# A gated delta-rule stage written as a pipeline over four tiles, with its triangular inverse accumulated in PSUM

**Trace summary.** How to read it: one execution, slowest core, us unless ns; L and a number is a source line. 1 busy time by engine, 2 the same in 40 slices (tenths; PEclk the granted TensorE clock), 3 DMA queues, 4 the chain that set the end, 5 groups by cost and what they waited for, 6 DMA issues and landing times. The chain is left out here.

```text
span 3800.5 us, 68666 instructions
## 1 busy us (share of the span) xinstructions
PE 3421.6 (90%) x26967; PEld 3062.5 (81%) x26967; DVE 2279.5 (60%) x4091; ACT 1344.4 (35%) x2437; POOL 223.4 (6%) x386
## 2 busy tenths in 40 slices
PE   7999999796877778698769789999999999999997
PEld 7999999665776667465548689899899899899895
DVE  2655556665555565676458756476476476475595
ACT  1433444361111111365324334344344344344353
POOL 0000000021000000100013300000000000000000
PEclk9999999897878898899889889999999999999999
DMA  6677756712010100301856564445545455454463
GB/s 213 174 216 227 235 152 191 213 63 50 23 32 24 33 23 17 106 12 42 288 161 220 184 192 134 152 125 167 166 127 153 154 157 163 129 162 147 136 201 124
DMA packets 706405, 521.55 MB, mean 137 GB/s; under 512 B 64648, under 2 KB 650615, under 8 KB 706043
## 3 DMA queue, kind: packets, MB, share of 16 engines
q1 hardware_dynamic: 659400, 429.25, 37.8%
q0 software_dynamic: 26576, 70.12, 5.3%
q10 hardware_dynamic: 20128, 17.83, 1.5%
HBM read 432.11 MB, written 86.05 MB: 136 GB/s over the span
## 5 line engine op out<-in xcount | busy, mean ns | idle before, releaser
L1219 PE MATMUL ps_gate_up<-h2T_group_high,w_gate_up_high 128*128 128x384 f32 (+1 forms) x2112 | 689.3, 326 | 22.6 <-DVE w_gate_up_low L1315 16.2
L1220 PE MATMUL ps_gate_up<-h2T_group_low,w_gate_up_high 128*128 128x384 f32 (+1 forms) x2112 | 688.2, 326 | 0.0
L1221 PE MATMUL ps_gate_up<-h2T_group_high,w_gate_up_low 128*128 128x384 f32 (+1 forms) x2112 | 688.2, 326 | 0.0
L1219 PEld LDWEIGHTS ps_gate_up<-h2T_group_high,w_gate_up_high 128*128 128x128 f32 x2112 | 398.5, 189 | 25.3 <-issue 25.3
L1220 PEld LDWEIGHTS ps_gate_up<-h2T_group_low,w_gate_up_high 128*128 128x128 f32 x2112 | 398.6, 189 | 0.0
L1221 PEld LDWEIGHTS ps_gate_up<-h2T_group_high,w_gate_up_low 128*128 128x128 f32 x2112 | 398.4, 189 | 0.0
L1315 DVE TENSOR_TENSOR w_gate_up_low<-w_gate_up,w_gate_up_high 128x1024 fp32r<-128x1024 f32 x264 | 322.1, 1221 | 62.1 <-ACT w_gate_up_high L1253 51.8
L1321 DVE TENSOR_TENSOR w_down_low<-w_down_ring,w_down_high 128x512 fp32r<-128x512 f32 x264 | 182.2, 692 | 290.6 <-ACT w_down_high L1259 290.4
L1253 ACT ACTIVATE w_gate_up_high<-w_gate_up 128x1024 fp32r<-128x1024 f32 x264 | 279.3, 1058 | 160.2 <-PE ps_gate_up L1221 137.3
L1259 ACT ACTIVATE w_down_high<-w_down_ring 128x512 fp32r<-128x512 f32 x264 | 166.0, 631 | 331.3 <-PE ps_down L1231 170.9
L433 PE MATMUL ps_feature<-hT_high,w_in_high 128*128 128x384 f32 (+1 forms) x816 | 272.0, 333 | 10.1 <-DVE hT_low L607 8.4
(11 more groups left out here) (435 smaller groups left out, 6649.4 us busy)
## 6 DMA issues: line engine op xcount, KB each, us to landing
w_gate_up<-in_w_gate SPq DMA_DIRECT2D x132, 512.0 KB, 3.6
w_gate_up<-in_w_up SPq DMA_DIRECT2D x132, 512.0 KB, 3.7
w_down_ring<-in_w_down SPq DMA_DIRECT2D x264, 256.0 KB, 2.7
w_in_ring<-in_w_in SPq DMA_DIRECT2D x84, 512.0 KB, 4.2
w_ada_ring<-in_w_ada SPq DMA_DIRECT2D x48, 512.0 KB, 5.1
s_ck_rows<-in_cache_c_k SPq DMA_DIRECT2D x32, 512.0 KB, 7.8
s_cv_rows<-in_cache_c_v SPq DMA_DIRECT2D x32, 512.0 KB, 7.5
d_convT<-scratch_convT SPq DMA_DIRECT2D x17, 576.0 KB, 4.3
```

Of the source, the lines that this page charges most:

```text
L1219: pe.matmul(out, w_high, h_high, start=(k == 0), stop=False)
L1220: pe.matmul(out, w_high, h_low, start=False, stop=False)
L1221: last = pe.matmul(out, w_low, h_high, start=False, stop=(k == DC - 1))
```

**Starting point.**

- time, median of 3 runs: 3812.28 us (3802.59 to 3815.49)
- time of the profiled execution: 3802.31 us
- its span: 3800.5 us
- busy over the span: PE, DVE, ACT, POOL: 90%, 60%, 35%, 6%
- mean granted clock of TensorE: 0.944
- this stage: from 865.45 us to 1535.1 us of the span

**Computes.**

```python
kb = k * beta
lower = jnp.where(strict, jnp.einsum("...id,...jd->...ij", kb, k) * decay, 0.0)
rhs = jnp.concatenate([v * beta, kb * jnp.exp(gc)[..., None]], -1)
sol = lax.linalg.triangular_solve(lower + jnp.eye(chunk, dtype=F32), rhs,
                                  left_side=True, lower=True, unit_diagonal=True)
u, w = sol[..., :dv], sol[..., dv:]
intra = jnp.where(causal, jnp.einsum("...id,...jd->...ij", q, k) * decay, 0.0)

def step(s, inp):
    q_i, k_i, u_i, w_i, gc_i, a_i = inp
    v_new = u_i - jnp.einsum("bhck,bhkv->bhcv", w_i, s)
    o = (jnp.einsum("bhck,bhkv->bhcv", q_i * jnp.exp(gc_i)[..., None], s)
         + jnp.einsum("bhcs,bhsv->bhcv", a_i, v_new))
    g_last = gc_i[..., -1:]
    s = (s * jnp.exp(g_last)[..., None]
         + jnp.einsum("bhck,bhcv->bhkv", k_i * jnp.exp(g_last - gc_i)[..., None], v_new))
    return s, o
```

**Change tried.** The sample tile is now tile 0 and the prompt tiles are 1 to 16, and the stage is straight code for every engine, one round k after the other, with no loop. In round k PE inverts tile k, takes the state steps of tile k-1, turns back the output of tile k-2 and prepares tile k+1, with the norms and sums of tile k+2. The pieces stand in turn: between a group Y and its group Z, and between two levels, there is one piece of another tile. Inputs have four buffers instead of two, and what outlives a round has three.

The inverse changes too. GpSimd multiplies L by minus the mask of each level before the level is reached (`mask_L`, six instructions a tile, into `d_minus_L`), so that the product Y needs no mask: ACT copies it out of PSUM (`product_copied`). The matmuls of Z add to what PSUM holds, X stays there from level 0 on (`first_inverse` puts it there with 24 matmuls against the identity), and DVE copies one half of the heads, ACT the other (`inverse_copied`). The mask of the exponents, which DVE added (line 2904), is added by a bf16 matmul in PSUM (`ident_half`, `mask_half`); ACT reads the exponents from PSUM.

Work moves between engines: the log diagonal (2882), the square of the output and the product with the gate go from DVE to GpSimd, the fading of the state goes from DVE to ACT in three instructions. GpSimd's copy of q is gone, since PE reads q where it was loaded. The order of the small steps on each engine follows the rounds.

```diff
-    TILES = SEQ // P
+    TILES = SEQ // P + 1
-    LEVELS = DELTA_LEVELS
-    S_LEVELS = 4
+    LEVELS, SLOTS, LATE = DELTA_LEVELS, 4, 3
...
-            body(0, 0, 0, "prompt")
-            with engine.Fori(0, TILES // 2 - 1) as i:
-                body(i * 2 + 1, 1, i, "prompt")
-                body(i * 2 + 2, 0, i + 1, "prompt")
-            body(TILES - 1, 1, TILES // 2 - 1, "sample")
-            body(TILES, 0, TILES // 2, None)
...
+            def mask_L(n, l):
+                if n and 1 <= l <= last_level(n - 1):
+                    pool.wait_ge(s["Y_done"], Y_base(n - 1) + l)
+                return pool.tensor_tensor(L[:, l], mats[:, late(n), :, 1, :], level_T[:, l].unsqueeze(1).to_broadcast([P, H, C]),
+                                          ALU.mult)
+
+            def first_masks(n):
+                pool.wait_ge(s["mats_ready"], 2 * n + 2)
+                mask_L(n, 0)
+                pool.drain()
+                if n:
+                    for half in range(2):
+                        pool.wait_ge(s[f"Z_done{half}"], X_base(n - 1) + 1)
+                pool.tensor_tensor(X_1[:], L[:, 0], ident[:].unsqueeze(1).to_broadcast([P, H, C]), ALU.add
+                                   ).then_inc(s["X_1_ready"], 1)
+                mask_L(n, 1).then_inc(s["L_ready"], 1)
...
+            def first_inverse(n):
+                pe.wait_ge(s["X_1_ready"], n + 1)
+                for half in range(2):
+                    if n:
+                        pe.wait_ge(s[f"X_ready{half}"], X_base(n))
+                    quadrants(inverse_at(1), lambda r, i: K["ident"][r, r], lambda r, i: X_1[r, i, :], heads_of(half), True, True)
+                    quadrants(inverse_at(0), lambda r, i: X_1[r, i, :], lambda r, i: K["ident"][r, r], heads_of(half), False, True
+                              ).then_inc(s[f"Z_done{half}"], 1)
...
+            def add_to_inverse(n, l):
+                pe.wait_ge(s["Y_ready"], Y_base(n) + l)
+                for half in range(2):
+                    if l < last_level(n):
+                        quadrants(inverse_at(0), lambda r, i: X[r, i, 1, :], lambda r, i: Y[r, i, :], heads_of(half), False, True)
+                    quadrants(inverse_at(1), lambda r, i: Y[r, i, :], lambda r, i: X[r, i, 1, :], heads_of(half), False, True
+                              ).then_inc(s[f"Z_done{half}"], 1)
...
+                pe.matmul(ps_P[:, 0:W], seq_sum[:, 0, :], flat(diag[:, halves[half]]), start=True, stop=True)
+                pe.matmul(ps_P[:, 0:W], ident_half[:], mask_half[:, int(sample(n))].rearrange("p j x -> p (j x)"),
+                          start=False, stop=True, skip_group_check=True).then_inc(s["G_done"], 1)
...
+            def product_copied(n, l):
+                act.wait_ge(s["Y_done"], Y_base(n) + l)
+                act.activation(Y[:].rearrange("p h c -> p (h c)"), ps_Y[:, 0:W], ACT.Identity).then_inc(s["Y_ready"], 1)
...
+                for j in range(J):
+                    last = act.activation(faded[:, j], state[:, j], ACT.Identity, scale=decay[:, late(n), c, j:j + 1])
+                last.then_inc(s["faded_ready"], 1)
...
-                        dve.wait_ge(s[f"Y_done{half}"], n * LEVELS + (l + 1))
-                        dve.tensor_tensor(Y[:, halves[half]], ps_Y[:, half, 0:HH * C].rearrange("p (h c) -> p h c", h=HH),
-                                          level[:, l].unsqueeze(1).to_broadcast([P, HH, C]), ALU.mult
-                                          ).then_inc(s[f"Y_ready{half}"], 1)
...
+            def inverse_copied(n, l):
+                dve.wait_ge(s["Z_done0"], X_base(n) + l + 1)
+                if l < last_level(n):
+                    last = dve.tensor_copy(flat(X[:, halves[0]]), ps_X[:, 0, 0:W])
+                else:
+                    last = dve.tensor_copy(XT[:, halves[0]], ps_X[:, 0, 0:W].rearrange("p (h a c) -> p h a c", a=2, c=C)[:, :, 1])
+                last.then_inc(s["X_ready0"], 1)
```

More of the change, by code:

```diff
@@ L2564, in _, with quadrants @@
         @block.tensor
         def _(pe):
-            def wait(name, value):
-                pe.wait_ge(s[name], value)
-                pe.sem_inc(s["pe_passed"], 1)
-            def quadrants(outs, lhs, rhs, half):
+            def quadrants(outs, lhs, rhs, heads, first, stop):
+                for i in heads:
+                    for c in range(2):
+                        r = rows_of[c]
+                        last = pe.matmul(outs(r, i), lhs(r, i), rhs(r, i), start=first and i == heads[0], stop=stop,
+                                         skip_group_check=True)
+                return last
@@ L2574, in quadrants, with products @@
+            def products(n, half):
+                pe.wait_ge(s["wgt_ready"], 2 * n + half + 1)
+                r = rows_of[half]
                 for j in range(J):
                     for c in range(2):
[L2576 to L2587 removed]
@@ L2620, in products @@
-                last.then_inc(s["qk_done"], 1)
-                pe.wait_ge(s["diag_ready"], n + 1)
-                pe.wait_ge(s["kv_ready"], n + 1)
-                for half in range(2):
-                    pe.matmul(ps_kv[:, half, 0:HH * 2 * C], seq_sum[:, 0, :], flat(diag[:, halves[half]]),
-                              start=True, stop=True).then_inc(s[f"G_done{half}"], 1)
[L2627 to L2632, removed]
-                    quadrants(lambda r, j: ps_A[r, half, j * C:(j + 1) * C],
-                              lambda r, i: mats[r, slot, i, 1, :], lambda r, i: K["ident"][r, r], half
-                              ).then_inc(s[f"Y_done{half}"], 1)
@@ L2681, in body @@
+                        r = rows_of[c]
+                        last = pe.matmul(ps_O[rows, c, h // 2 * C:(h // 2 + 1) * C], k_beta[r, late(n), h * HD:(h + 1) * HD],
+                                         XT[r, at(h), :], start=True, stop=True)
                 last.then_inc(s["wT_done"], 1)
@@ L2683, in body @@
                     for c in range(2):
[L2684 to L2686 removed]
+                        r = rows_of[c]
+                        pe.matmul(ps_V[r, h * HD:(h + 1) * HD], XT[r, at(h), :], v_beta[r, late(n), h * HD:(h + 1) * HD],
                                   start=(h == 0), stop=False, skip_group_check=True)
[L2688 to L2690 removed]
@@ L2746, in _, with intra @@
-            first = (0, 0, 0, False)
-            norms(*first)
-            sums_and_kv(*first)
-            products(*first)
-            turn_L(*first)
-            tiles(pe, body)
+            def intra(n, c):
+                r = rows_of[c]
+                for h in range(H):
+                    last = pe.matmul(ps_O[r, 1, h * HD:(h + 1) * HD], mats[r, late(n), at(h), 0, :],
+                                     v_new[r, h * HD:(h + 1) * HD], start=True, stop=True)
+                return last
```

1018 lines of the change are left out of this document (579 added, 439 removed).

**Estimate beforehand.** Bound by one chain where PE and DVE take turns, PE's work largest. Stage: 30 us lead, 17 rounds at 28.2 us, 17 and 14 us, 540 against 669.7; from 3802.31 to 3673, plus 6: 3679 us, range 3640 to 3745.

**Outcome.** New time over old: 0.961, so faster.

The changed kernel takes 3661.82 us (median of 4 runs, 3657.10 to 3662.89) where the kernel before took 3811.12 us: a ratio of 0.961, with a 95% interval from 0.959 to 0.963. The forecast of 3679 us lies 17 us above it, and the measured time lies inside the likeliest case. The profiled execution took 3662.05 us at a span of 3660.6 us. One of the six executions of e2_turn_between further down took 15930 us and is left out of its ratio and median.

A forecast was written before the change was run, and what follows sets the result against it.

The forecast's parts named there:

- likeliest case: Whole kernel: 28.2 us a tile, 3645 to 3713 us by the bounds of idle time; chance 0.58.
- The tile: Steady round on PE: 26.2 us of work, 1.0 idle and 1.0 lost by the clock, 28.2 us.
- Doublings: PE's 64x64 matmuls in the inverse's levels: 192 a tile, 32 groups at 0.35 us, 11.2 us.
- Preparation: PE's norms, exponents, rows of k and v, products, sums and turned output: together 7.1 us a tile.
- The bf16 mask matmuls: Two matmuls a tile adding the exponents' mask on PE: 0.2 us each, 0.4 us; upper end 1.56 us.
- The clock: PE in steady tiles: norms and sums standing together lose 1.0 us a tile, bounds 0 to 4.6 us.
- The covers: Pieces of other tiles, 0.7 to 1.5 us, stand beside most copies; idle 1.0 us a tile, 0 to 2.
- GpSimd holds DVE up: Rival: short DVE instructions on SBUF wait for GpSimd's; 3 us a tile, 51 us, 3730 us; chance 0.13.
- Pieces arrive late: Rival: unready pieces hold up PE's in-order list; ten at 0.5 us, 85 us, 3764 us; chance 0.10.
- it does not pay: Rival: an unseen wait fills the gain, tile near 36 us, within 0.3% of now; chance 0.04.
- The clock stays down: Rival: thin matmuls keep PE at 1.2 GHz; about 49 us a tile, 4035 us at half clock; chance 0.05.
- All covers hold: Rival: every cover holds with clock 1.0; 26.4 us a tile, 3645 us or a little less; chance 0.10.

The follow-up runs named there:

- e2_turn_between: Changed kernel with the output's three 128x128 transposes moved between the norms and the sums; 3665.26 us, 0.964 of the kernel before.
- e9_norms_split: Changed kernel with norms split three and three, output transposes between norms and sums, DVE's fade of sample states moved to round 1; 3649.62 us.
- e10_all_behind: Changed kernel with no piece between a level's product and addition, and state steps as one chain behind the last level; 3789.04 us.
- e4_masks_dve: Changed kernel with masks of levels 1 to 5 back on DVE, multiplied where ACT copied the product; 3667.13 us, 0.9642 of the kernel before.
- e8_dve_all: Changed kernel with level masks, log diagonal, output squares and their product with the gate back on DVE; 3674.91 us.
- e5_after_again: The changed kernel itself, unaltered, run again as a base; 0.9629 of the kernel before.
- e11_after_base: The changed kernel itself, unaltered, run as a base on another chip; 3666.58 us, 0.9629 of the kernel before.

**Why the prediction was right, point by point.**

**The tile**, forecast as 26.2 us of work, 1.0 idle and 1.0 lost by the clock. The work can now be read directly: 26.58 us in the tile of e9_norms_split above, which ran at clock 1.0 throughout. The idle time is 0.34 us and what remains of 28.2 us, 1.3 us, is the clock. So 28.2 was right, as the sum of three terms that were off by 0.4, 0.7 and 0.3 us and cancel: the number is in part luck. The wait that was to make up the idle time, for the copy between level 0 and the first Y, is not there: DVE copies one half of the heads at 1108.92 us, 0.56 us, beside the other half's groups, and the first Y starts at 1109.62, right behind them. PE's timeline of one tile of the changed kernel at clock 1.0 shows where within the work:

```profile
1093.86 0.33 PE L2669 MATMUL ps_d_prepared<-d_expo_mask_half,d_ident_half 128*128 128x384 bf16 x1
1094.12 0.56 PE L2623 MATMUL ps_d_inverse<-d_LX,d_inverse 64*64 64x64 f32 x12
...
1095.66 0.87 PE L2742 MATMUL ps_d_v<-d_state,d_wT 128*64 128x128 f32 x6
...
1107.95 0.56 PE L2623 MATMUL ps_d_inverse<-d_inverse_first,const_ident 64*64 64x64 f32 x12
...
1109.62 1.04 PE L2623 MATMUL ps_d_LX<-d_inverse,d_minus_L 64*64 64x64 f32 x21
```

- *Doublings*, forecast 11.2 us: too low. Four groups of level 0 take 1109.62 - 1107.95 = 1.67 us, not 1.4, and an addition takes 1095.66 - 1094.12 = 1.54, not 1.4. The 0.35 us of a group within a run of equal groups left out what the first and the last group of a run add.
- *Preparation*, 7.1 us: too high, as said there; by the fall's timeline above the norms hold PE for 1018.89 - 1017.56 = 1.33 us, not 1.50, and the sums for 1019.63 - 1018.89 = 0.74, not 1.3.
- *The bf16 mask matmuls*, 0.4 us: 1094.12 - 1093.86 = 0.26 us each, 0.5 together. The upper bound of 1.56 us was far off.
- *The clock*, 1.0 us of 0 to 4.6: 1.3 us. The place named there was right, the falls stand behind norms and sums, but not that the two stand together: parting them left the falls (e2_turn_between), and splitting the norms took 1.1 us a tile away (e9_norms_split).

**The covers.** Right: e10_all_behind takes away nothing but the order, on PE, ACT and DVE, and loses the gain. The masks on GpSimd and the work moved off DVE were costed as hidden and are worth 0.2 to 0.3 us a tile (e4_masks_dve, e8_dve_all). The buffers, the inverse kept in PSUM, its copies by two engines and the exponents' mask on PE were in every one of these runs, so that the order would do without them is not shown.

**GpSimd holds DVE up** (0.13). The lock is there, as the DVE and GpSimd timelines of the changed kernel show, but it is not paid for:

```profile
1109.56 1.00 POOL L2579 TENSOR_TENSOR d_out_gated<-d_out,d_gate 128x384 f32<-128x384 f32 x1
...
1110.52 2.93 POOL L2549 TENSOR_TENSOR d_minus_L<-d_matrices,delta_level_T 128x384 f32<-128x384 f32 x3
```

```profile
1109.85 0.73 DVE L3069 TENSOR_TENSOR d_factor_logs<-d_sums,d_norm_logs 128x6 f32<-128x6 f32 x1
1110.51 0.15 DVE L3070 TENSOR_TENSOR d_factor_logs<-d_sums,d_norm_logs 128x6 f32<-128x6 f32 x1
1110.58 0.96 DVE L3071 TENSOR_TENSOR d_minus_gc<-d_norm_logs,d_sums 128x6 f32<-128x6 f32 x1
```

A sum of 6 columns ends when the gated product does, 0.73 us, and the next that starts beside a mask takes 0.96 us; the one between takes 0.15. That is the size of rows 7. The seven short instructions of `factor_logs` take 0.52 us each on average over the 13 tiles, where they took 0.16, which makes 2.5 us a tile of DVE (3 forecast). The chain behind it, the rows of k and v, waited for the factors twice in 13 tiles, 0.4 us in all: levels 0 and 1 cover it. GpSimd's load was 170.24 / 13 = 13.1 us a tile (13.9 forecast), the log diagonal the 2 us that I took, with 0.98 us for two of its four instructions at 973.72 us in GpSimd's timeline.

**Pieces arrive late** (0.10) and **it does not pay** (0.04) have no waits to speak for them. **The clock stays down** (0.05) fell too: 0.95. **All covers hold** (0.10) was right on the idle time, but not on the clock. By its 26.4 us a tile it comes to 3679 - 17 x 1.8 = 3648 us, not 3645; e9_norms_split, with the clock at 1.00, takes 27.1 us a tile and 3649.62 us.

**The ends.** Lead 893.57 - 859.31 = 34.3 us (30 forecast); the rounds with the sample 1381.9 - 893.6 = 488.3 us (496); emptying 1401.1 - 1381.9 = 19.2 us (14). The errors cancel: 541.8 against 540. The stage gave 127.9 us of the 129. The 17 us between 3679 and 3662 are therefore not the stage's: 6.1 us lie ahead of it and 5.9 us behind it, which I took as unchanged, and 6 us are those for the median, which the runs after don't show; the stage takes 1 us back.

The 12 us outside the stage can't be put down to the change. The unrolled kernel, whose code ahead of the stage is that of the kernel before, starts the stage at 860.27 us, 5.2 us earlier than the kernel before did, so the smaller masks are not the reason. Behind the stage the changed kernel itself takes 2259.5 us here, 2264.7 in e5_after_again and 2263.1 in e11_after_base, where the kernel before took 2265.4. Single traces differ by as much in the same code.

The range was drawn too wide for its reason. Idle time of 0 to 2 us a tile, taken at 1.0, moves the sum by 17 us either way, 3662 to 3696 us; 3645 to 3713 is twice that. The measured 3661.82 us lies at the edge of the narrower one.

**What to carry to other kernels.**

When one engine does most of a chain and idles at each hand-over, write the order of several tiles out so that ready work stands at every hand-over. Here the gain went with that order: with all other parts of the change left in place, the kernel without it was no faster than the old one as straight code, while where the helping work ran, on DVE or GpSimd, mattered by about 0.3%. Price a hand-over by undoing one kind at a time and then all, since the prices don't add: 3.9 and 1.9 us a tile alone, 8.3 together. When idle time is gone, look at the granted clock next: splitting six matmuls of 2 columns into two groups, with two small moves beside it, was worth as much as removing the loop, 17 us each.

**What the runs showed of the hardware.**

A busy TensorE is not yet one that keeps its clock. The Trainium skill, "TensorE: Matmul & The Clock Gate", section "What's actually happening", says that the clock follows how busy PE has been, and I leaned on it; in the changed kernel PE's busy share was 1.00 in the us in which the clock fell from 1.00 to 0.50, so the measurement decides: a full PE did not keep its clock here. In both falls shown PE had done products of 64x64 and then the six norms of 2 columns. Dense 128x128 work put behind the norms did not stop the falls and cost 13 us; with the norms in two groups of three the clock stayed at 1.00 over 13 tiles.
